# Newton steps of the delta-rule inverse on whole 128x128 block-diagonal matrices instead of on pairs of 64x64 tiles

## What was changed

The helper `chunks` goes, and both products of a step call `four`: four matmuls of whole 128x128 matrices (128 rows of weights, 128 columns out, 128 columns moving) into one bank, bank 3 for the residual and bank 6 for the step. The products of the zero blocks are computed too. The copy by ScalarE and the update by VectorE become one operation each over 128 partitions x 512 columns. Each of them raises its semaphore by 2 where two operations raised it by 1 each. What TensorE is given between the products, and the order of everything else, stay.

```diff
-        RESID_BANKS, STEP_BANKS, W_BANKS = (3, 2), (6, 5), (7, 6)
+        RESID_BANK, STEP_BANK, W_BANKS = 3, 6, (7, 6)
...
             for k in range(5):
                 act.wait_ge(sem("residual"), 5 * v - 4 + k)
-                for c in range(2):
-                    act.activation(chunk(resid, c), chunk(ps[:, RESID_BANKS[c], :], c),
-                                   ACT.Copy).then_inc(sem("resid_copied"), 1)
+                act.activation(resid, ps[:, RESID_BANK, :], ACT.Copy).then_inc(sem("resid_copied"), 2)
...
                 dve.wait_ge(sem("inv_product"), 5 * v - 4 + k)
-                for c in range(2):
-                    dve.scalar_tensor_tensor(chunk(inv, c), chunk(inv, c), 2.0, chunk(ps[:, STEP_BANKS[c], :], c),
-                                             ALU.mult, ALU.subtract).then_inc(sem("inv_ready"), 1)
+                dve.scalar_tensor_tensor(inv, inv, 2.0, ps[:, STEP_BANK, :], ALU.mult,
+                                         ALU.subtract).then_inc(sem("inv_ready"), 2)
                 dve.drain()
...
-            def chunks(banks, w, r):
-
-                for m in range(4):
-                    for c in range(2):
-                        ins = pe.matmul(chunk(ps[:, banks[c], :], c)[:, m, :], chunk(w, c)[:, m, :], chunk(r, c)[:, m, :],
-                                        start=m == 0, stop=True, skip_group_check=True)
-                return ins
-
...
             for k in range(5):
                 hold(pe, sem("inv_ready"), 12 * v - 10 + 2 * k)
-                chunks(RESID_BANKS, inv, low_m).then_inc(sem("residual"), 1)
+                four(RESID_BANK, inv, low_m).then_inc(sem("residual"), 1)
                 more(fill["residual"][k])
                 hold(pe, sem("resid_copied"), 10 * v - 8 + 2 * k)
-                chunks(STEP_BANKS, resid, inv).then_inc(sem("inv_product"), 1)
+                four(STEP_BANK, resid, inv).then_inc(sem("inv_product"), 1)
                 more(fill["step"][k])
```

## What the kernel has to compute

```python
def unit_lower_inverse(lmat):
    C = lmat.shape[-1]
    eye = jnp.eye(C, dtype=jnp.float32)
    nil = -lmat
    inv = eye + nil
    powk = nil
    for _ in range(int(math.log2(C)) - 1):
        powk = jnp.matmul(powk, powk)
        inv = jnp.matmul(inv, eye + powk)
    return inv

# in chunk_gated_delta_rule, C = 64
lmat = jnp.where(strict, jnp.einsum('bnihd,bnjhd->bnhij', kb, k) * decay, 0.0)
tinv = unit_lower_inverse(lmat)
u = jnp.einsum('bnhij,bnjhd->bnihd', tinv, vb)
w = jnp.einsum('bnhij,bnjhd->bnihd', tinv, kb * eg)
```

## Baseline

| | |
|---|---|
| time, median of 3 | 2285.08 us |
| the profiled execution: its own time, its span | 2284.91 us, 2283.1 us |
| TensorE clock granted over the span | 0.999 |
| PE busy (whole span) | 2269.2 us, 99% |
| PEld, DVE, ACT busy | 87%, 71%, 48% |
| share of PE in the chain that ended last | 95% |
| the Newton products (line 741): records, mean of the 480 in 120 to 350 us | 960, 224 ns |
| 140 to 200 us (60 us in the first groups): PE, DVE, ACT busy | 59.88, 43.77, 29.90 us |
| waits of PE for another engine, 140 to 330 us | 0.6 us in all |

### Its profile

One profiled execution on the slowest core, in us unless ns is written; L12 is line 12 of the kernel. 1 busy time (PEld: TensorE's weight loads), 2 busy tenths in 40 slices (PEclk: granted clock), 3 DMA queues, 4 the chain that ended last, 5 costly groups with the idle time before them and its releaser, 6 DMA issues.

```text
span 2283.1 us, 38481 instructions
## 1 busy us (share of the span) xinstructions
PE 2269.2 (99%) x14484; PEld 1994.4 (87%) x14484; DVE 1616.4 (71%) x2354; ACT 1085.0 (48%) x1452; POOL 37.9 (2%) x55
## 2 busy tenths in 40 slices
PE   9999999999999999999999999999999999999998
PEld 9999978888888888888899999788888888888886
DVE  5877765887778778555568677658777777775555
ACT  5455444644444444444454554445444444444443
POOL 0000010000000000000000000100000000000000
PEclk9999999999999999999999999999999999999999
DMA  8543436455556555555544433465555555565553
GB/s 247 171 126 118 141 114 224 161 184 185 192 192 193 191 185 202 186 198 202 191 148 148 140 119 111 148 203 179 190 184 184 184 187 193 193 212 190 184 195 136
DMA packets 295949, 401.35 MB, mean 176 GB/s; under 512 B 9384, under 2 KB 269634, under 8 KB 284098
## 3 DMA queue, kind: packets, MB, share of 16 engines
q1 hardware_dynamic: 295572, 400.19, 53.0%
q10 hardware_dynamic: 302, 0.12, 0.0%
HBM read 398.20 MB, written 2.10 MB: 175 GB/s over the span
## 4 chain that ended last, share of the span: by engine, by line
PE 95%; DVE 3%; ACT 1%; DVEq 1%; issue 0%; DMA 0%; POOL 0%; SPq 0%; ACTq 0%; POOLq 0%
PE ps L1620 28%; PE ps L1601 16%; PE ps L1602 15%; PE ps L1603 15%; PE ps L1626 14%; PE ps L741 1%; DVE w_lo L1228 1%; PE ps L804 1%; DVE h_both L1250 0%; ACT w_hi L1011 0%; PE ps L747 0%; PE ps L819 0%; PE ps L813 0%; PE ps L1745 0%; DVE x L1280 0%
## 5 line engine op out<-in xcount | busy, mean ns | idle before, releaser
L1011 ACT ACTIVATE w_hi<-raw 128x1024 fp32r<-128x1024 f32 x740 | 780.0, 1060 | 988.9 <-PE ps L1626 522.0
L1228 DVE TENSOR_TENSOR w_lo<-raw,w_hi 128x1024 fp32r<-128x1024 f32 x744 | 894.0, 1222 | 469.1 <-ACT w_hi L1011 460.2
L1620 PE MATMUL ps<-h_both,w_hi 128*128 128x512 f32 x2816 | 885.0, 396 | 0.9 <-DVE h_both L1250 0.9
L1626 PEld LDWEIGHTS ps<-h_both,w_lo 128*128 128x128 f32 x2816 | 529.0, 188 | 125.1
L1626 PE MATMUL ps<-h_both,w_lo 128*128 128x256 f32 x2816 | 553.2, 278 | 0.0
L1620 PEld LDWEIGHTS ps<-h_both,w_hi 128*128 128x128 f32 x2816 | 428.6, 189 | 1.3 <-issue 1.3
L1601 PE MATMUL ps<-w_hi,h_both 128*128 128x512 f32 x960 | 376.7, 392 | 1.5 <-DVE w_lo L1228 1.1
L1603 PE MATMUL ps<-w_hi,h_both 128*128 128x512 f32 x960 | 373.7, 389 | 0.0
L1602 PE MATMUL ps<-w_lo,h_both 128*128 128x512 f32 x960 | 373.6, 389 | 0.0
L1601 PE MATMUL ps<-h_both,w_hi 128*128 128x256 f32 x1216 | 356.2, 293 | 0.5 <-DVE h_both L1250 0.5
L1602 PE MATMUL ps<-h_both,w_hi 128*128 128x256 f32 x1216 | 343.8, 283 | 0.0
(11 more groups left out here) (214 smaller groups left out, 1199.1 us busy)
## 6 DMA issues: line engine op xcount, KB each, us to landing
raw<-in_ffn_w_up SPq DMA_DIRECT2D x88, 2048.0 KB, 8.0
raw<-in_ffn_w_down SPq DMA_DIRECT2D x44, 2048.0 KB, 7.6
raw<-in_w_in SPq DMA_DIRECT2D x37, 2048.0 KB, 8.2
raw<-in_w_out SPq DMA_DIRECT2D x64, 512.0 KB, 6.4
x<-in_x SPq DMA_DIRECT2D x8, 256.0 KB, 6.7
raw<-in_w_in SPq DMA_DIRECT2D x4, 512.0 KB, 7.5
scratch<-in_norm_mix_post SPq DMA_DIRECT2D x2, 1024.0 KB, 9.6
scratch<-in_norm_ffn_post SPq DMA_DIRECT2D x2, 1024.0 KB, 9.8
```

Source lines behind the costliest of these rows:

```text
L1011: act.activation(w_hi[:, own(q, s), :], raw_part(l, q, s), ACT.Copy).then_inc(hi_done, 1)
L1228: dve.tensor_tensor(w_lo[:, own(q, s), :], raw_part(l, q, s), w_hi[:, own(q, s), :].bitcast(F32), ALU.subtract).then_inc(lo_done, 1)
L1620: pe.matmul(ps[:, up_bank(q - P_UP, i), :], w_hi[:, own(q, s), c:c + P], h_both[:, k, :, :].rearrange("p a n -> p (a n)"), start=k == 0, s ...
L1626: return pe.matmul(ps[:, up_bank(q - P_UP, i), 0:T], w_lo[:, own(q, s), c:c + P], h_hi[:, k, :], start=False, stop=True, skip_group_check= ...
```

## On the chip

About level: a run takes 0.17% more time than it did.

| | before | after |
|---|---|---|
| median | 2285.09 us (22 runs, 2284.68 to 2285.75) | 2288.97 us (22 runs, 2288.65 to 2289.45) |
| ratio after / before | | 1.0017, 95% interval 1.0011 to 1.0023 |
| span of the profiled execution | 2283.1 us | 2287.1 us |

What follows compares the result with a forecast made beforehand. The prediction took TensorE to bound the kernel: 60 products at 0.08 us more each add 4.8 us to 2285.09 us, less 0.5 us for gaps in the last groups, giving 2289.4 us, with a range of 2286.0 to 2293.5 us.

Steps and rivals of the forecast that it cites:

- TensorE bounds the stage, and the change is priced by what a product pushes apart: Newton products on TensorE: 0.81 us as quarters, 0.88 to 0.89 as wholes; 0.08 us more each, 4.8 us over 60.
- The evacuation: VectorE's update falls from 2 x 418 to about 690 ns, ScalarE's copy likewise; 0.5 us taken off in all.
- The gaps that I had named: Last group of a layer: a few TensorE gaps of 0.2 us, awaiting a weight split queued behind evacuation; 0.5 us off.
- The other side: Last groups regain 0.2 us at most of 20 products, projection restarts 0.1 us faster everywhere: about 2281 us; chance of faster 0.08.
- both terms: Products on TensorE cost 4.8 us more; shorter evacuation gives back 0.5 us in the last group of a layer.

## Looking back

### Why the time rose by 3.9 us, as predicted

The main cause of the measured outcome is TensorE's own time for a Newton product: the sixteen 64x64 records in two quarters of the array, and what they cost the projection around them, took 0.80 us, and the eight whole 128x128 records take 0.89 us. TensorE was busy 99% of the span before, so these 60 differences reach the end almost undiminished: 50.7 us of products became 54.9, and the time went from 2285.09 to 2288.97 us. With the matmuls changed alone, and the evacuation still in two operations of the old length, the kernel took 2289.3 us against 2285.32 us beside it: the loss is in the matmuls. With the evacuation changed alone it took 2283.13 us: that part is no loss, and by its median a gain of 2.2 us, with an interval of the ratio that just reaches 1.

Point by point:

- **TensorE bounds the stage, and the change is priced by what a product pushes apart.** Right. The prediction took 1.05 us from the start of the matmul ahead to that of the second one behind, less two distances of 0.12 us between starts of the projection's matmuls, for the old product, and doubled what two whole float32 matmuls in the scan cost (0.44 us) for the new one. It said 0.08 us more per product; 0.088 us is measured (1.130 less 1.042 us). Busy time would have misled: the records of the old products sum to over 200 us (960 of 224 ns), those of the new ones to about 130 (480 of 274 ns), since they overlap.
- **Why the two are so near each other.** Making every product twice over separates the parts. The second product of quarters added 0.47 us, that of wholes 0.89 us. So the old product was 0.47 us of work and 0.33 us paid once, for a later start of the first 64x64 matmul (0.21 us behind the start of the matmul ahead instead of 0.12) and a slow restart of the projection; the new one is work alone. The change removed 0.33 us of switching and bought 0.42 us of streaming. The Trainium skill, "TensorEngine Tiling (Array Packing)", Key Properties, states that a change of the tiling mode drains TensorE, and the same place that different tiles can load weights and multiply in parallel; the trace agrees with both. For the first, the 0.33 us are there only where the shape changes from 128x128 to 64x64 and back. For the second, running the four matmuls of one quarter ahead of those of the other, instead of by turns, made the distance from record to record 50 ns where it was 31, and the kernel 14.6 us slower.
- **The evacuation.** The update was predicted at about 690 ns and takes 686. I took off 0.5 us, for gaps in the last group of a layer, where TensorE waits for VectorE to split a weight tile. This is the term that was mis-sized, and misplaced: about 1.0 us came back in the first two groups of each layer. The two-operation update had come 0.19 us too late for the third product of each of these groups (4 products at 0.99 us, now 0.89), and in each one matmul of the scan over the chunks behind the inverse starts 0.06 us sooner. In the last groups only about 0.2 us came back. The gaps that I had named are real: with the evacuation changed alone, four of them fell from 0.22 to 0.11 us. With whole matmuls the same four stayed at 0.22 us.
- **The other side.** The way named to a faster kernel was a restart 0.1 us quicker everywhere, and gaps of 0.2 us gone at the last groups' products. It did not come about. The quicker entry and restart are real, but they were already in the 0.44 us for two whole matmuls, so they were no gain on top of the sum; and of the gaps all but about 0.2 us stayed.
- **The sum.** 4.8 less 0.5 us was predicted, 3.9 measured, 4.0 between the spans. By the traces it is 60 x 0.088 = 5.3 us, less 4 x 0.19 us at the third products of these groups, 4 x 0.06 us in the scan and about 0.2 us in the last groups, 4.1 us. So both terms were too small, the cost by 0.5 us and what comes back by 0.7 us, and the forecast came within 0.5 us of the measured time partly by luck, since the two errors nearly cancel.
- **The gains do not add.** The shorter evacuation is worth 2.2 us beside quarter matmuls, and only about 0.3 us beside whole ones (2289.3 against 2288.97 us, each with a ratio of 1.0017 to the kernel before, so not resolved). Part of what it could remove was gone by itself: with whole matmuls and the evacuation in two operations the wait at the third product was already down to 0.07 us. The rest it does not reach, and the likely reason is that a product of wholes is ready later. VectorE's update, where it waits for the product, starts 1.17 us after the product's first record instead of 0.73, and though it is 0.18 us shorter it ends 1.85 us after that record instead of 1.60. With quarters and the shorter evacuation it ends after 1.49 us. The scan behind the inverse shows the same: with quarters one matmul of it came 0.15 us sooner and the next 0.08 us more, with wholes the first came 0.06 us sooner and the next not at all.

### What to carry to other kernels

Price a block of small matmuls by the starts of its neighbours and not by its records: a switch to quarters of the array and back cost 0.33 us here, as much as three whole 128x128 float32 records. Sixteen quarter records by turns still beat eight whole ones, by 0.09 us (0.80 against 0.89). With twice the records behind one switch they beat them by 0.51 us (1.27 against 1.78), and with one quarter after the other, instead of by turns, they lose to them by 0.19 us (1.08 against 0.89). So a block of quarters is worth more the longer it is, and here it beats the wholes only if its matmuls alternate between the quarters. When a change bundles a matmul shape with an evacuation shape, try each alone: here one lost 4 us, and the other cost nothing and may have gained 2.

### What the runs showed of the hardware that I had not expected

- Two 64x64 quarters working by turns gave 31 ns from the start of one float32 record of 64 columns to the next, one quarter after the other 50 ns: side by side is 1.6 times as fast, not twice.
- With the quarter products made twice, TensorE stood for 5.8 us at the first turn of the loop over the groups and for 2.26 us soon after, with nothing to wait for in the trace. After the first stand the granted clock was 0.56 on average over 10 us, mostly 0.50, the lower level of 1.2 GHz, with matmuls starting 0.21 us apart instead of 0.12; 11.3 us in all. In the pass behind that turn nine packets of instructions were fetched, where the kernel before and the one with whole products made twice fetched none. That kernel has 15444 TensorE matmuls in its trace and 66 packets on its first instruction queue (q8) in all; the other two have 14484 and 52. So the stall goes together with instructions that are fetched in a second pass. Why they are is open: in the second layer the loop, with the same matmuls in its body, took its second pass with no packet and no stall, so its length alone does not explain it, and no run varied anything else about it.
- A wait of 0.19 us on VectorE, four times, and one of 0.23 us in the scan, four times, appeared in no list of waits: the trace's modelled ends of matmuls cover such gaps, and only the distance from start to start shows them.
